# Token norms of a decoder block: from a transposed product of summed squares to squares of a row-major copy of x

## The edit

Each core also gets its x row-major (`x_rows`: 8 tiles of 128 tokens x 1024 channels, 512 KB each) and loads it through six slots. ScalarE takes the even tiles and VectorE the odd ones; one instruction squares a tile and leaves the sum of each row in a column of `small`. The product `ssq` and the additions are gone. The transposes of the factors and their copy move behind the first pairs of index products; the splits of the later key chunks move behind the first and the fourth relu. The value column of the last head is copied unscaled and multiplied with the factors later, by GpSimd.

```diff
-    o = ["ik", ("k", 0), ("w", C_IQ), ("w", C_IQ + 1), "iw", "ssq", ("w", C_IQ + 2), "iwt", "v7", "rrt", "iq"]
-    o += [("dots", h) for h in range(NH)] + ["hdots", ("k", 1)]
+    o = ["ik", ("k", 0), ("w", C_IQ), ("w", C_IQ + 1), "iw", ("w", C_IQ + 2), "iwt", "v7", "iq"]
+    o += [("dots", h) for h in range(4)] + ["rrt"] + [("dots", h) for h in range(4, NH)] + ["hdots", ("k", 1)]
...
-    sq = at("sq", [SQUARES, S], f32, CV)
+    x_tok = at("x_tok", [TOKEN_SLOTS, D], f32, CV)
...
+        ACT_TILES = [0, 2, 4, 6]
+        DVE_TILES = [1, 3, 5, 7]
...
     sync queue, after x and iw_raw:
-            for p in range(HT):
+            def load_tokens(t):
+                if t >= TOKEN_SLOTS:
+                    sp.wait_ge((tok_act, tok_dve)[t % 2], 1)
+                sp.dma_start(token_tile(t), x_rows[t]).then_inc(tok_loaded[t], 16)
+
+            load_chunk(C_IQ)
+            sp.dma_start(const[:], consts).then_inc(const_in, 16)
+            for p in (1, 2):
+                load_tokens(2 * p - 2)
+                load_tokens(2 * p - 1)
                 load_chunk(C_IQ + p)
-            sp.dma_start(const[:], consts).then_inc(const_in, 16)
+            load_chunk(C_KEY[1])
+            load_chunk(C_IQ + 3)
+            for t in range(4, ST):
+                load_tokens(t)
             sp.dma_start(cbias[:], cbias_dram).then_inc(cbias_in, 16)
             sp.dma_start(hbias[0:2], hbias_dram).then_inc(hbias_in, 16)
-            for c in range(C_KEY[1], C_Q + 1):
+            for c in range(C_KEY[2], C_Q + 1):
                 load_chunk(c)
...
     TensorE:
-            def token_squares():
-                take("ssq")
-                pe.wait_ge(square_sum, SUMS)
-                for t in range(ST):
-                    last = T.matmul(psum("ssq")[:, t:t + 1], sq[:, 0, t * P:(t + 1) * P], ones[:, 0:1], start=True,
-                                    stop=True)
-                ends(last, "ssq")
...
+                if n == 3:
+                    factors_to_rows(n)
                 if n == 8:
+                    wait_evacuated(pe, "rrt")
                     halo_dots()
...
     ScalarE:
-                A.activation(sq[:, square_slot(d)], x_in[:, d], ACT.Square).then_inc(square_done, 1)
+            def token_square(t):
+                act.wait_ge(tok_loaded[t], 16)
+                A.activation(token_tile(t), token_tile(t), ACT.Square, accum_out=small[:, 24 + t:25 + t]).then_inc(tok_act, 1)
...
-            for d in range(DT - 4, DT):
-                square(d)
+            token_square(ACT_TILES[0])
+            token_square(ACT_TILES[1])
...
             A.copy(v7_T[HD:P], psum("ik")[HD:P]).then_inc(freed("ik"), 1)
-            wait_evacuated(act, "ssq")
-            sqrt(small[:, 8:16], small[:, 0:8])
-            hi_upto(C_KEY[2])
-            wait_output(act, "rrt")
-            A.copy(rr_row[0:ST], psum("rrt")[0:ST, 0:P]).then_inc(freed("rrt"), 1)
+            token_square(ACT_TILES[2])
+            token_square(ACT_TILES[3])
             wait_output(act, "iq")
             A.copy(iq_hi[:, 2:HT], by_pair("iq")[:, 2:HT]).then_inc(iq_hi_done, 1)
-            hi_upto(C_KEY[3])
...
+                if hh == 0:
+                    act.wait_ge(tok_dve, len(DVE_TILES))
                 A.activation(rel[:, hh % 2], psum(("dots", hh))[:], ACT.Relu).then_inc(freed(("dots", hh)), 1)
+                if hh == 0:
+                    act.wait_ge(var_done, 1)
+                    sqrt(small[:, 8:16], small[:, 0:8])
+                    hi_upto(C_KEY[2])
+                if hh == 3:
+                    wait_output(act, "rrt")
+                    A.copy(rr_row[0:ST], psum("rrt")[0:ST, HALF:HALF + P]).then_inc(freed("rrt"), 1)
+                    hi_upto(C_KEY[3])
...
     GpSimd, after keys_lo(3):
+            pool.wait_ge(rr_done, 1)
+            wait_evacuated(pool, "v7")
+            G.tensor_tensor(v7_f[:], v7_f[:], rr8[:].unsqueeze(2).to_broadcast([P, ST, HD]),
+                            ALU.mult).then_inc(v7_scaled, 1)
...
     VectorE:
-                step(square_sum, V.tensor_tensor(sq[:, 0], sq[:, 0], sq[:, square_slot(d)], ALU.add))
+            def token_square(t):
+                dve.wait_ge(tok_loaded[t], 16)
+                V.scalar_tensor_tensor(token_tile(t), token_tile(t), 1.0, token_tile(t), ALU.mult, ALU.mult,
+                                       accum_out=small[:, 24 + t:25 + t]).then_inc(tok_dve, 1)
...
-            V.tensor_tensor(v7_f[:], by_head(psum("v7")[:, 0:HALF]), rr8[:].unsqueeze(2).to_broadcast([P, ST, HD]),
-                            ALU.mult).then_inc(freed("v7"), 1)
+            V.tensor_copy(v7_f[:], by_head(psum("v7")[:, 0:HALF])).then_inc(freed("v7"), 1)
             lo_upto(C_KEY[1])
+            token_square(DVE_TILES[2])
             dve.wait_ge(iq_hi_done, 2)
             V.tensor_tensor(iq_lo[:, 2:HT], by_pair("iq")[:, 2:HT], iq_hi[:, 2:HT].bitcast(f32),
                             ALU.subtract).then_inc(freed("iq"), 1)
+            token_square(DVE_TILES[3])
+            v, root, inv, t = small[:, 0:8], small[:, 8:16], rr8[:], small[:, 16:24]
+            dve.wait_ge(tok_act, len(ACT_TILES))
+            dve.wait_ge(tok_dve, len(DVE_TILES))
+            V.tensor_scalar(v, small[:, 24:24 + ST], 1.0 / D, EPS, ALU.mult, ALU.add).then_inc(var_done, 1)
+            dve.wait_ge(var_done, 1)
+            inverse_sqrt(0, v, root, inv, t)
+            V.tensor_tensor(inv, inv, t, ALU.mult).then_inc(rr_done, 1)
+            dve.wait_ge(rr_done, 1)
 
             lo_upto(C_KEY[2])
```

More of the change, by code:

```diff
@@ L84 @@
 HALVED_X = 4
-SQUARES = 6
+TOKEN_SLOTS = 6
 EARLY_TILES = DOWN_PARTS["dn_c"].start // P
@@ L194, in slots, with build @@
     return place, before, lap
-def build(nc, xT, gain_dram, iw_dram, wts, consts, cbias_dram, hbias_dram, gfin_dram, out_dram, hs_dram, rr_dram):
+def build(nc, xT, x_rows, gain_dram, iw_dram, wts, consts, cbias_dram, hbias_dram, gfin_dram, out_dram, hs_dram, rr_dram):
     f32, f32r, bf16 = mybir.dt.float32, mybir.dt.float32r, mybir.dt.bfloat16
@@ L208, in build @@
     PLACE, held = {}, [0] * 4
-    fixed = {"ik": 0, ("k", 0): 1, "iq": 2, "ssq": 3, "v7": 1, "rrt": 0, "iw": 1, "iwt": 0, "hdots": 2, ("k", 1): 1,
+    fixed = {"ik": 0, ("k", 0): 1, "iq": 2, "v7": 1, "rrt": 1, "iw": 1, "iwt": 0, "hdots": 2, ("k", 1): 1,
              "hscore": 3, ("k", 2): 0, ("k", 3): 1, "hcol": 2}
@@ L249, in build @@
     v_st = at("v_st", [ST, NH, 2, HD], f32r, CV)
-    v7_T = at("v7_T", [S], f32, CV + 4 * KB)
+    v7_T = at("v7_T", [S], f32, CV + 28 * KB)
     ik_hi = at("ik_hi", [S], f32r, IP)
@@ L349, in build @@
         ones_set, blocks_zero, qblocks_zero = sem("ones_set"), sem("blocks_zero"), sem("qblocks_zero")
-        gained_hi, gained_lo, square_done = sem("gained_hi"), sem("gained_lo"), sem("square_done")
-        square_sum, table_ready = sem("square_sum"), sem("table_ready")
+        gained_hi, gained_lo = sem("gained_hi"), sem("gained_lo")
+        table_ready = sem("table_ready")
+        tok_loaded = [sem(f"tok_loaded{t}") for t in range(ST)]
+        tok_act, tok_dve, v7_scaled = sem("tok_act"), sem("tok_dve"), sem("v7_scaled")
         var_done, sqrt_done, newton, rr_done = sem("var_done"), sem("sqrt_done"), sem("newton"), sem("rr_done")
@@ L450, in build, with token_tile @@
         EARLY_GATES = 5
-        SUMS = DT - 1
-        def square_slot(d):
-            return d if d < SQUARES else d - SQUARES + 1
+        ACT_TILES = [0, 2, 4, 6]
+        DVE_TILES = [1, 3, 5, 7]
+        def token_tile(t):
+            return x_tok[:, t % TOKEN_SLOTS]
         POOL_RANKS = 2
@@ L573, in chunk_product, with all_tokens @@
                 return last
-            def all_tokens(name, c, between=None):
-                take(name)
+            def all_tokens(name, c, between=None, taken=False):
+                if not taken:
+                    take(name)
                 wait_low(pe, c)
@@ L611, in _ @@
             for n in range(WARM_UP):
-                T.matmul(psum("ssq")[:, 0:P], ones[:], ones[:], start=True, stop=True)
+                T.matmul(psum("hscore")[:, 0:P], ones[:], ones[:], start=True, stop=True)
             for n in range(4):
-                T.matmul(psum("ssq")[:, 0:P], warm[:, 0:P], warm[:, 0:P], start=True, stop=True)
+                T.matmul(psum("hscore")[:, 0:P], warm[:, 0:P], warm[:, 0:P], start=True, stop=True)
             wait_x(pe, 0, HALVES[0])
             for n in range(4):
-                T.matmul(psum("ssq")[:, 0:2 * NQ], warm[:, 0:P], warm[:], start=True, stop=True)
+                T.matmul(psum("hscore")[:, 0:2 * NQ], warm[:, 0:P], warm[:], start=True, stop=True)
             first_blocks = [b.start for b in PIECE_BLOCKS]
@@ L660, in small_transposes, with factors_to_rows @@
                 last_value()
+            def factors_to_rows(n):
                 pe.wait_ge(rr_done, 1)
-                ends(T.transpose(psum("rrt")[0:ST, 0:P], rr8[:], ident), "rrt")
```

(54 more changed lines are left out.)

## The program it belongs to

```python
def rms_norm(x, g):
    y = x * lax.rsqrt(jnp.mean(x * x, axis=-1, keepdims=True) + EPS)
    return y * g

xn = rms_norm(h, norm_mix_g)
q, k, v, iq, ik, iw, ch, cb, cc, gates = split(xn @ w_in)
# index scores (top 256 keys of each query):
dots  = einsum('bqhd,bsd->bqhs', iq, ik)
score = einsum('bqhs,bqh->bqs', relu(dots), iw)
# then sparse attention, a gated short convolution, W_o, and a convolutional FFN
```

## Where the time went without the edit

| | us |
|---|---|
| time, median of 3 | 359.61 |
| profiled execution, its own time | 357.88 |
| span of its slowest core (the others from 354.5) | 355.5 |
| TensorE busy | 347.0 |
| VectorE busy | 280.7 |
| ScalarE busy | 157.4 |
| GpSimd busy | 106.8 |

### Its profile

One profiled execution on the slowest core, in us unless ns is written; L12 is line 12 of the kernel. 1 busy time (PEld: TensorE's weight loads), 2 busy tenths in 40 slices (PEclk: granted clock), 3 DMA queues, 4 the chain that ended last, 5 costly groups with the idle time before them and its releaser, 6 DMA issues.

```text
span 355.5 us, 6312 instructions; the slowest of 8 cores (354.5 to 355.5 us)
## 1 busy us (share of the span) xinstructions
PE 347.0 (98%) x2497; PEld 322.1 (91%) x2497; DVE 280.7 (79%) x520; ACT 157.4 (44%) x243; POOL 106.8 (30%) x89
## 2 busy tenths in 40 slices
PE   7999999999999999999999999999999999999993
PEld 7779867889999999999988999999999999999983
DVE  1779889999999988999948884216767888886974
ACT  3688564532582227300588871233101122326932
POOL 0001102699798906800480000023002222220000
PEclk9999999999999999999999999999999999999999
DMA  6997330366999955033359425899999999559921
GB/s 135 317 317 275 122 119 3 118 188 198 294 303 354 318 214 167 12 118 118 120 156 303 175 81 158 236 336 331 350 319 333 337 335 328 195 183 308 322 77 60
DMA packets 23989, 77.61 MB, mean 218 GB/s; under 512 B 2828, under 2 KB 4628, under 8 KB 23832
## 3 DMA queue, kind: packets, MB, share of 16 engines
q1 hardware_dynamic: 22484, 73.78, 63.4%
q10 hardware_dynamic: 1476, 3.43, 3.4%
HBM read 74.29 MB, written 0.54 MB: 211 GB/s over the span
## 4 chain that ended last, share of the span: by engine, by line
PE 81%; DVE 6%; DMA 3%; ACT 3%; issue 2%; SPq 2%; POOL 2%; DVEq 0%; ACTq 0%; POOLq 0%
PE pair L571 45%; PE pair L561 9%; PE pair L563 9%; PE pair L562 9%; DMA x_in<-xT_dram 3%; DVE sq L1490 2%; PE pair L705 2%; PE pair L855 2%; POOL v_st L1422 2%; SPq L495 1%; DVE xg L1496 1%; PE pair L802 1%; PE pair L842 1%; ACT v_f L1176 1%; DVE ik_lo L1513 1%
## 5 line engine op out<-in xcount | busy, mean ns | idle before, releaser
L571 PE MATMUL pair<-hg,w_raw 128*128 128x130 f32 x704 | 79.1, 274 | 0.0
L571 PEld LDWEIGHTS pair<-hg,w_raw 128*128 128x128 f32 x704 | 78.9, 190 | 0.0
L571 PE MATMUL pair<-xo,w_raw 128*128 128x130 f32 (+1 forms) x576 | 66.8, 276 | 0.2 <-ACT v_st L1177 0.2
L571 PEld LDWEIGHTS pair<-xo,w_raw 128*128 128x128 f32 x576 | 65.8, 191 | 0.8 <-ACT v_st L1177 0.4
L434 POOL TENSOR_TENSOR w_lo<-w_raw,w_hi 128x1024 fp32r<-128x1024 f32 x10 | 23.6, 2366 | 65.4 <-ACT w_hi L970 65.4
L1577 DVE MAX8 top<-score 128x8 f32<-128x1024 f32 x32 | 39.3, 1227 | 1.0
L1578 DVE MATCH_REPLACE8 score<-top,score 128x1024 f32<-128x1024 f32 x32 | 38.7, 1209 | 0.0
L1252 ACT ACTIVATE sg<-y 128x256 f32<-128x256 f32 x11 | 4.6, 416 | 57.6 <-DVE y L1744 57.6
L970 ACT CAST w_hi<-w_raw 128x1024 fp32r<-128x1024 f32 x29 | 29.3, 1047 | 0.9 <-DMA w_raw<-wts_dram 0.9
L1737 DVE TENSOR_SCALAR y<-upm,const 128x128 f32<-128x128 f32 x44 | 23.5, 576 | 0.8
L434 DVE TENSOR_TENSOR w_lo<-w_raw,w_hi 128x1024 fp32r<-128x1024 f32 x19 | 22.1, 1218 | 2.5 <-ACT w_hi L970 2.5
(11 more groups left out here) (258 smaller groups left out, 684.9 us busy)
## 6 DMA issues: line engine op xcount, KB each, us to landing
w_raw<-wts_dram SPq DMA_DIRECT2D x125, 512.0 KB, 7.5
x_in<-xT_dram SPq DMA_DIRECT2D x8, 256.0 KB, 8.4
x_in<-xT_dram SPq DMA_DIRECT2D x4, 512.0 KB, 13.1
k_st<-k_lo ACTq DMA_DIRECT2D x8, 256.0 KB, 6.0
w_raw<-wts_dram SPq DMA_DIRECT2D x4, 256.0 KB, 8.0
s_bc<-hs_dram ACTq DMA_DIRECT2D x1, 1024.0 KB, 4.6
x_res<-xT_dram SPq DMA_DIRECT2D x8, 65.0 KB, 3.2
cbias<-cbias_dram SPq DMA_DIRECT2D x1, 512.0 KB, 18.2
```

The source lines that it names most:

```text
L571: last = T.matmul(out, w_raw[s][:, first_block + k], x[:, k, cols], start=k == 0, stop=k == blocks - 1)
```

## A guess before measuring

TensorE was taken to bound the kernel from 20 to 56 us; the 2.3 us saved are swallowed and the last index products come 4.5 us late, so about 4.3 us slower: 363.8 us, range 359.5 to 366.8.

## Timing with the edit

Run time went up by 2.4%.

| | before | after |
|---|---|---|
| time, median, us | 359.42 | 367.44 |
| lowest, us | 357.95 | 366.61 |
| span of the slowest core in the profile, us | 355.5 | 365.1 |
| spans of the cores, medians over dies at full clock, us | 354.9 | 363.9 |

The ratio is 1.0239, with a 95% interval of 1.0210 to 1.0268: slower by 8 us.

A forecast was written before the change was run, and what follows sets the result against it.

The forecast's parts named there:

- The tiles' arrival: Row-major x on the sync queue at 334 GB/s: the last tile ends at 12.4 MB and lands near 43 us.
- starts near 48.5 us: VectorE's first score step, behind the second key chunk's cast and subtraction (1.05 and 1.23 us): near 48.5 us, not 45.82.
- the landing of key chunk `k 2`: On the sync queue, this chunk ends at 13.5 MB and lands near 46.2 us.
- The stall for key chunk `k 3`: VectorE waits for its cast, behind the fourth relu and the factors' copy: stretch to the third score step grows about 2.3 us.
- The last pair of index products: TensorE waits for PSUM that the fifth relu frees at 56.9 us, so this pair starts 4.5 us later than 52.4.
- 2.3 us could come off: TensorE between 20 and 56 us: the removed product, 1.95 us, and 0.31 us idle before the transpose of the factors.
- the case that it named for the other side: Faster queue, score steps by about 46 us, no second stall: removed product counts in full, 357.4 us; over 2% faster: 0.02.
- Top-k has a little slack: VectorE's top-k, some 5 us late, has a little slack before the logits.

## Review

### Why the prediction was wrong

The forecast was 363.8 us, at most 366.8, slower by 4.3; it came out at 367.44, slower by 8.0 (9.0 in the spans). The direction and the outline of the mechanism were right: extra bytes and moved casts delay the score steps of VectorE, these hold PSUM that TensorE needs, and what TensorE saves is lost in the wait. The step that sets when the score steps start was wrong, and the clock was left out.

**Main cause, as measured.** The change puts squares that wait for late row-major tiles, and the casts of two key chunks, in front of the relus that free PSUM. With tiles of an eighth of the bytes the spans fell from 363.9 to 359.9 us; with the cast of key chunk `k 3` two relus earlier instead, to 360.5; with both, to 356.1, where the kernel before has 354.9. The added bytes and the late cast of `k 3` are thus 7.8 of 9.0 us, in about equal parts, each with its share of the lower clock told below.

**The tiles' arrival was forecast nearly right.** From 334 GB/s and the order of the loads the last tile was put at 43 us; ScalarE's square of tile 6 could start at 43.98 (42.7 to 45.6 over the cores). The narrow tiles moved the first relu from 47.2 to 42.1 us.

**The step that failed: the first score step "starts near 48.5 us". It started at 50.78.** The forecast let the landing of key chunk `k 2` (which it calls the second; 46.2 us), its cast and its subtraction set this time, and took the first relu to be done by then. In fact the cast of the index queries waits on ScalarE behind the square of tile 6, their subtraction on VectorE behind that cast, the square of tile 7 behind the subtraction, and the first relu behind that square, since the relus write into the slots of tiles 6 and 7: 43.98 + 1.2 (square and row sum) + 0.4 + 0.4 + 1.2, with the gaps, is 47.2. Only behind this relu come the root of the factors and the Newton step (done at 49.60 us) and the cast of `k 2` (done at 49.43), so the subtraction started at 49.63. From the first relu to the first score step it was at least 3.55 us on every core, against 1.15 in the kernel before. The Trainium skill says in "TensorE: Matmul & The Clock Gate", "Architectural detail: the array is 16× 32×32, not 1× 128×128", that ScalarE and VectorE take their work strictly in order. The trace agrees: ScalarE sat idle 2.46 us before tile 6, while the index queries, whose cast came next in its queue, were finished from 42.3 us on.

The landing was too early in the forecast as well. On four of the eight cores ScalarE waited for `k 2` until 48.1 to 49.1 us, which put 0.4 to 1.1 us on top; the path by the first relu alone would have given 49.5 to 52.4 us, over the cores. Why that chunk landed 2 to 3 us behind the estimate is open. Over the eight cores the first score step came 6.1 us later than before (median 51.0 against 44.9), where the forecast had 2.7.

**The stall for key chunk `k 3` was right.** Forecast 2.3 us, measured 2.31, with whole tiles and with narrow ones.

**The last pair of index products, forecast 4.5 us late, was 7.0 late** (59.36 against 52.37 us, on the two profiled cores, of which that of before was its kernel's latest); over the medians of the cores it was 8.2 late. 2.3 of the missing 2.5, or 3.4 of the missing 3.7, come from the failed step.

**The second term: the clock, which the forecast left out.** After idle times of 2.9 and 2.8 us TensorE ran on at a lower granted clock, 0.84 on average from 50 to 60 us and 0.85 from 60 to 70. Its matrix products then started every 0.43 us instead of every 0.23, about the ratio of its two levels, 1.2 and 2.4 GHz. From the last pair of index products to the next group of small products, the halo's, it took 4.60 us, against 3.08 before: 1.5 us lost behind the last stall. With the 7.0 us that gives the 8.5 us by which these products came later (63.96 against 55.45 us, on the two profiled cores). Four of the eight cores lost 1.3 to 1.5 us in this way and four lost nothing there, which takes the median from 8.2 to 9.1 us. The earlier low stretch, from 49.4 us, cost nothing of its own, as TensorE had to wait afterwards anyway. The Trainium skill describes in "TensorE: Matmul & The Clock Gate", "HAM oscillation — how this bites in real kernels", that waits for data let the clock fall, so that the next piece of work starts slowly. Its example has waits for DMA of about 3 to 5 us. Here the waits were for PSUM and shorter, 2.8 and 2.9 us, and the trace shows the slow start behind them too.

**A stall that looked like a loss was none.** TensorE also waited 2.4 us for ScalarE's copy of the first keys, held up by a tile. With the squares moved behind it this stall vanished and the spans stayed at 364.0 us.

**"2.3 us could come off" was too much.** The forecast took them as swallowed, so this didn't move its number, but the case that it named for the other side, 357.4 us, rested on them. With the product cut from 1.95 to 0.28 us in the kernel before, and nothing added, the ratio was 0.9978 (0.9952 to 1.0004) and the spans were 0.2 us shorter. The chain of waits of before had said so: it left TensorE right there, for VectorE's additions, its index keys and a copy on ScalarE. TensorE was busy nearly all the time, and yet not alone in setting the time.

**"Top-k has a little slack" held.** It began 7.6 us later than before, and no new wait of TensorE showed behind 64 us.

Left open: the last 1.2 us, which remain with narrow tiles and the early cast of `k 3`. In that run the first score step still came 1.0 us later than before, with the root of the factors, the Newton step and the split of `k 2` between it and the first relu, and waits of TensorE of 2.7 us in total behind it. That this order is their cause is argued from the trace; no run took it away. The value column on GpSimd (1.05 us, at 120 us) and the row sums of the squares weren't tried by themselves.

### What to carry to other kernels

A wait inserted into an engine's queue delays all that stands behind it, so the cost of an early step that depends on a transfer is read from the next instruction in that queue that frees a buffer, and on from there, engine by engine, up to the one that is busy. When an engine is full and the chain of waits still leaves it, work taken from it there can come back as idle time, as it mostly did here (1.7 us taken away, 0.2 us gained). Several stalls on one chain are one cost: removing the first only made the next one longer.

### What the runs showed of the hardware

Behind idle times of 2.4 to 2.9 us on TensorE stood stretches of about 3 us at the lower clock, on some cores and not on others. The low stretch need not begin with the first product after the idle time; in TensorE's timeline of the kernel with the cast of `k 3` moved earlier (core 2) it began 1.6 us later:

```profile
54.77 0.50 PE L717 MATMUL pair<-ik_hi,iq_hi 64*128 64x512 f32 x2 [2.45 <-issue]
...
56.42 0.79 PE L578 MATMUL pair<-xg,w_hi 128*128 128x512 f32 x1
...
59.77 0.40 PE L717 MATMUL pair<-ik_hi,iq_lo 64*128 64x512 f32 x2
```

The product at 56.42 us and those up to 59.3 us started every 0.43 us or later, those from 59.77 us on every 0.23 us; the granted clock was 0.83 on average from 50 to 60 us. Where this falls differs from core to core, and so does its cost: with narrow tiles, two cores with a mean clock of 0.986 took 360.9 and 361.6 us, those at 0.999 to 1.000 took 358.0 to 358.1. On those two the stretch from the last pair of index products to the halo's products took 5.6 us instead of 3.1. The clock is thus worth some 3 us here with the same program.

A square with its row sum costs ScalarE 1.06 us and a read of the accumulator of 0.18 to 0.19, VectorE 1.22 and 0.08, for 128x1024 in float32; the squares alone took ScalarE 1.04 us before, and VectorE's addition 1.22.
